# Shifts, key norms, scans and decays ahead of a chunked recurrence, rearranged over three engines

## The diff under test

A shift takes one VectorE step: ScalarE writes `(1 - mu) * p` to the destination beside the padded copy, and VectorE adds `mu` times the token before. ScalarE also makes the key product, its square and the gain mix. The key norms are summed for each token and head into 32 columns of one bank, rooted and inverted there, and spread to tiles by matmuls with a broadcast column. The running sums are one scan of 512 with a mask that restarts at each chunk. The decay of a token and that of the token before are two views of one tile with a column of padding for each chunk, instead of a subtraction and two exponentials. The fillers are 8 ahead of the recurrence instead of 32, and 16 instead of 10 for each tile behind it.

```diff
@@ -54,7 +54,8 @@
 HB = P // 2
 
 
-FILL_PREP = 32
+FILL_PREP = 8
+FILL_MEAN = 16
 
 
 WINDOW_CHUNK = (4, 4, 8, 8)
@@ -165,12 +167,11 @@
-        sgw = ar("sgw", 66.25, [P, RT, T])
+        sgw = ar("sgw", 66.125, [P, RT, T + NCH])
@@ -320,6 +322,26 @@
         def half(t, b, second):
 
             return t.rearrange("p (n s b) -> p n s b", s=2, b=b)[:, :, second, :]
+
+        def shift_to(l, m):
+
+            if m == M_WA:
+                return wa[:]
+            if m in (M_GL, M_GLV):
+                return gl_s[:, m - M_GL, :]
+            if m < M_K:
+                return qr[:, m - M_R, 1, :]
+            if m < M_V:
+                return k_f[:, m - M_K, :]
+            return ka_mix[(m - M_V) % 2][:] if l else v_f[:, m - M_V, :]
+
+        def by_chunk(t):
+
+            return t.rearrange("p (c t) -> p c t", c=NCH)
+
+        def decay_of(d, first):
+
+            return sgw[:, d, :].rearrange("p (c t) -> p c t", c=NCH)[:, :, first:first + P]
 
         block = ctx.enter_context(nc.Block())
@@ -642,8 +664,30 @@
                         close(name)
                 for m in range(M_K + 1, M_K + RT):
                     projection(("p", l, m), "w_in", l, m, h_in)
+                projection(("p", l, M_R), "w_in", l, M_R, h_in)
+                name = ("kk", l)
+                bank = begin(name, "aux")
                 for d in range(RT):
-                    ones_sum(("kk", l, d), tmp[:, d, :], K_HEADS, ("kksq_ready", (l, d)))
+                    pe.wait_ge(sem("kksq_ready"), count("kksq_ready", (l, d)))
+                    for c in range(NCH):
+                        o = 2 * (NCH * d + c)
+                        ins = pe.matmul(bank[:, o:o + 2], tmp[:, d, c * P:(c + 1) * P], kst[:, K_HEADS, 0:P:HEAD],
+                                        start=(o == 0), stop=(d == RT - 1), skip_group_check=True)
+                ins.then_inc(done_sem(name), 1)
+                close(name)
+                projection(("p", l, M_R + 1), "w_in", l, M_R + 1, h_in)
+                for d in range(RT):
+                    name = ("kki", l, d)
+                    bank = begin(name, "aux")
+                    pe.wait_ge(sem("kk_inverse"), count("kk_inverse", l))
+                    for c in range(NCH):
+                        for i in range(2):
+                            o = 2 * (NCH * d + c) + i
+                            ins = pe.matmul(bank[HEAD * i:HEAD * i + HEAD, c * P:(c + 1) * P],
+                                            kkr[:, o:o + 1].to_broadcast([P, HEAD]), kst[:, K_ID, :], start=True, stop=True)
+                    ins.then_inc(done_sem(name), 1)
+                    close(name)
+                for d in range(2, RT):
                     projection(("p", l, M_R + d), "w_in", l, M_R + d, h_in)
                 for d in range(RT):
                     projection(("p", l, M_V + d), "w_in", l, M_V + d, h_in)
@@ -658,7 +702,7 @@
                 for d in range(RT):
                     pe.wait_ge(*moved(("y", l, NCH - 1)))
                     ones_sum(("mean", l, d), qr[:, d, 1, :], K_HEADS)
-                    fill(10)
+                    fill(FILL_MEAN)
                     ones_sum(("var", l, d), yt[d % 2][:], K_HEADS, ("var_ready", (l, d)))
                     name = ("g", l, d)
                     bank = begin(name, "aux")
@@ -1039,10 +1083,40 @@
 
                 if n >= 2:
                     act.wait_ge(sem("ps_ready"), count("ps_ready", (l, order1[n - 2])))
+                if l and m >= M_V + 2 and m < M_V + RT:
+                    act.wait_ge(sem("v_mixed"), count("v_mixed", (l, m - M_V - 2)))
                 job = ("p", l, m)
                 act.wait_ge(*done(job))
-                af(zbuf[n % 2][:, ZPAD:ZPAD + T], bank_of(job)[:], ACT.Copy).then_inc(bank_read(job), 1)
+                ins = af(zbuf[n % 2][:, ZPAD:ZPAD + T], bank_of(job)[:], ACT.Copy)
+                ins.then_inc(sem("scalar_step"), 1)
+                act.wait_ge(sem("scalar_step"), passed("scalar_step"))
+                ins = af(shift_to(l, m), bank_of(job)[:], ACT.Copy, scale=omk[:, 8 + m:9 + m])
+                ins.then_inc(bank_read(job), 1)
                 act.wait_ge(bank_read(job), turn(job))
+
+            def key_parts(l, d):
+
+                if d >= 2:
+                    act.wait_ge(sem("ka_used"), count("ka_used", (l, d - 2)))
+                ins = af(ka_mix[d % 2][:], b_f[:, d, :], ACT.Identity, bias=omk[:, d:d + 1], scale=col1(l, "k_a", d))
+                ins.then_inc(sem("scalar_step"), 1)
+                act.wait_ge(sem("scalar_step"), passed("scalar_step"))
+                act.wait_ge(sem("ps_ready"), count("ps_ready", (l, M_K + d)))
+                af(qr[:, d, 0, :], k_f[:, d, :], ACT.Copy, scale=col1(l, "k_k", d)).then_inc(sem("scalar_step"), 1)
+                act.wait_ge(sem("scalar_step"), passed("scalar_step"))
+                af(tmp[:, d, :], k_f[:, d, :], ACT.Square, scale=col1(l, "k_k", d)).then_inc(sem("kksq_ready"), 1)
+                act.wait_ge(sem("kksq_ready"), passed("kksq_ready", (l, d)))
+
+            def decays(l, d):
+
+                act.wait_ge(sem("lcum_ready"), count("lcum_ready", (l, d)))
+                ins = af(decay_of(d, 0)[:, :, 0:1], by_chunk(sgw[:, d, 0:T])[:, :, HB - 1:HB], ACT.Exp, scale=EXP_MHALF)
+                ins.then_inc(sem("scalar_step"), 1)
+                act.wait_ge(sem("scalar_step"), passed("scalar_step"))
+                af(decay_of(d, 1), by_chunk(lcum[:, d, :]), ACT.Exp, scale=-EXP_MHALF).then_inc(sem("scalar_step"), 1)
+                act.wait_ge(sem("scalar_step"), passed("scalar_step"))
+                af(lcum[:, d, :], lcum[:, d, :], ACT.Exp, scale=EXP_MHALF).then_inc(sem("decay_ready"), 1)
+                act.wait_ge(sem("decay_ready"), passed("decay_ready", (l, d)))
 
             def block1(l):
                 if l == 0:
@@ -1058,7 +1132,7 @@
                 for d in range(RT):
                     job = ("zw", l, d)
                     act.wait_ge(*done(job))
-                    af(sgw[:, d, :], bank_of(job)[:], ACT.Sigmoid, bias=col1(l, "w0", d)).then_inc(bank_read(job), 1)
+                    af(sgw[:, d, 0:T], bank_of(job)[:], ACT.Sigmoid, bias=col1(l, "w0", d)).then_inc(bank_read(job), 1)
                     act.wait_ge(bank_read(job), turn(job))
                     job = ("za", l, d)
                     act.wait_ge(*done(job))
@@ -1075,30 +1149,22 @@
                 act.wait_ge(sem("scalar_step"), passed("scalar_step"))
                 af(gl_s[0:32, 1, :], gl_s[0:32, 1, :], ACT.Sigmoid).then_inc(sem("sgl_ready"), 1)
                 act.wait_ge(sem("sgl_ready"), passed("sgl_ready", l))
-                for n in range(3, 7):
-                    evac_shift(l, order1[n], n)
-
-                act.wait_ge(sem("lcum_ready"), count("lcum_ready", l))
+                for d in range(RT):
+                    evac_shift(l, order1[3 + d], 3 + d)
+                    key_parts(l, d)
+                    decays(l, d)
                 af(sscal[:], sscal[:], ACT.Exp, scale=-EXP_MHALF).then_inc(sem("scalar_step"), 1)
                 act.wait_ge(sem("scalar_step"), passed("scalar_step"))
-                for d in range(RT):
-                    root(("kk", l, d), tmp[:, d, :], 1.0, 3)
-                    af(sgw[:, d, :], sgw[:, d, :], ACT.Exp, scale=-EXP_MHALF).then_inc(sem("scalar_step"), 1)
-                    act.wait_ge(sem("scalar_step"), passed("scalar_step"))
-                    if d >= 2:
-
-                        act.wait_ge(sem("r_ready"), count("r_ready", (l, d - 2)))
-                    ins = af(e_neg[d % 2][:], lcum[:, d, :], ACT.Exp, scale=-EXP_MHALF)
-                    ins.then_inc(sem("scalar_step"), 1)
-                    act.wait_ge(sem("scalar_step"), passed("scalar_step"))
-                    ins = af(lcum[:, d, :], lcum[:, d, :], ACT.Exp, scale=EXP_MHALF)
-                    ins.then_inc(sem("decay_ready"), 1)
-                    act.wait_ge(sem("decay_ready"), passed("decay_ready", (l, d)))
-                    evac_shift(l, order1[7 + d], 7 + d)
-                for d in range(RT):
-                    evac_shift(l, order1[11 + d], 11 + d)
-
-                act.wait_ge(sem("r_ready"), count("r_ready", (l, RT - 1)))
+                evac_shift(l, order1[7], 7)
+                job = ("kk", l)
+                act.wait_ge(*done(job))
+                ins = af(kkr[:], bank_of(job)[:, 0:RT * NCH * 2], ACT.Sqrt, bias=eps[:, 3:4], scale=1.0)
+                ins.then_inc(bank_read(job), 1)
+                act.wait_ge(bank_read(job), turn(job))
+                for n in range(8, 15):
+                    evac_shift(l, order1[n], n)
+
+                act.wait_ge(sem("wkv_in"), count("wkv_in", l))
                 for c in range(NCH):
                     for i in range(3):
                         job = ("tok", l, c, i)
@@ -1547,6 +1613,8 @@
                 dve.wait_ge(sem("vector_step"), passed("vector_step"))
```

(123 more changed lines are left out.)

## The computation

```python
ps = token_shift(p[..., :N_SHIFT], mu_shift[l])      # p + mu * (p of the token before - p)
...
log_w = -jax.nn.softplus(-(w0 + jnp.tanh(wl) @ w_up)) - 0.5
decay = jnp.exp(-jnp.exp(log_w.astype(f32)))
a = jax.nn.sigmoid(a0 + al @ a_up)
g = jax.nn.sigmoid(gl) @ g_up
...
kk = heads(k * k_k)                                  # 8 heads of 64 features
kk = kk / jnp.maximum(jnp.sqrt(jnp.sum(kk * kk, axis=-1, keepdims=True)), 1e-12)
k = k * (1 + (a - 1) * k_a)
r_h, k_h, v_h, a_h, w_h = heads(r), heads(k), heads(v), heads(a), heads(decay)

y = wkv7_scan(r_h, w_h, k_h, v_h, kk, a_h)
mean = jnp.mean(y, axis=-1, keepdims=True)
var = jnp.mean(jnp.square(y - mean), axis=-1, keepdims=True)
y = (y - mean) * lax.rsqrt(var + EPS_GN)
```

## The kernel as it stood

| | |
|---|---|
| median of 3 runs | 4047.55 us (4045.89 to 4049.76) |
| profiled execution, its own time and its span | 4045.97 us, 4044.2 us |
| TensorE busy | 3757.4 us (93%) |
| VectorE busy | 1830.2 us (45%) |
| ScalarE busy | 829.1 us (21%) |
| GpSimd busy | 2247.9 us (56%) |
| mean granted TensorE clock | 0.966 of full speed |

### One profiled run, no edit

How to read it: one execution, slowest core, us unless ns; L and a number is a source line. 1 busy time by engine, 2 the same in 40 slices (tenths; PEclk the granted TensorE clock), 3 DMA queues, 4 the chain that set the end, 5 groups by cost and what they waited for, 6 DMA issues and landing times.

```text
span 4044.2 us, 52799 instructions
## 1 busy us (share of the span) xinstructions
PE 3757.4 (93%) x21204; PEld 3029.4 (75%) x21204; DVE 1830.2 (45%) x2504; ACT 829.1 (21%) x1286; POOL 2247.9 (56%) x2218
## 2 busy tenths in 40 slices
PE   5799899999799899999899999999998999999997
PEld 4577578887577578888787667888777776778886
DVE  5845564244954563123733545212365535542124
ACT  2221110002212110002421432000243225220002
POOL 4421667786421667774555345777644463557773
PEclk9899999999899999998999998999989999989998
DMA  4222344342122344332223222333222231323332
GB/s 183 78 68 84 120 150 143 117 154 79 59 64 79 123 154 123 97 97 66 73 79 110 63 82 80 95 98 97 94 63 69 75 115 50 105 71 98 97 97 68
DMA packets 192194, 386.06 MB, mean 95 GB/s; under 512 B 21456, under 2 KB 21584, under 8 KB 190288
## 3 DMA queue, kind: packets, MB, share of 16 engines
q1 hardware_dynamic: 169776, 338.24, 27.5%
q10 hardware_dynamic: 22176, 44.45, 3.2%
HBM read 361.64 MB, written 20.97 MB: 95 GB/s over the span
## 4 chain that ended last, share of the span: by engine, by line
PE 81%; DVE 13%; ACT 4%; issue 1%; DMA 1%; ACTq 0%; SPq 0%; DVEq 0%
PE psum L385 17%; PE psum L386 17%; PE psum L387 17%; PE psum L430 3%; PE psum L452 3%; PE psum L432 3%; PE psum L431 2%; PE psum L405 2%; PE psum L406 1%; PE psum L407 1%; PE psum L881 1%; PE psum L856 1%; DVE units L1733 1%; PE psum L538 1%; PE psum L528 1%
## 5 line engine op out<-in xcount | busy, mean ns | idle before, releaser
L2118 POOL TENSOR_SCALAR w_hi<-raw 128x512 fp32r<-128x512 f32 x1082 | 744.1, 688 | 1580.6 <-DMA raw<-weight_chunks 1578.6
L2120 POOL TENSOR_TENSOR w_lo<-raw,w_hi 128x512 fp32r<-128x512 f32 x1082 | 1468.1, 1357 | 90.2
L385 PE MATMUL psum<-in_hi,w_hi 128*128 128x512 f32 x1968 | 785.6, 399 | 30.7 <-ACT zbuf L1044 26.4
L386 PE MATMUL psum<-in_lo,w_hi 128*128 128x512 f32 x1968 | 769.5, 391 | 0.0
L387 PE MATMUL psum<-in_hi,w_lo 128*128 128x512 f32 x1968 | 768.9, 391 | 0.0
L385 PEld LDWEIGHTS psum<-in_hi,w_hi 128*128 128x128 f32 x1968 | 371.9, 189 | 124.0 <-ACT zbuf L1044 28.3
L386 PEld LDWEIGHTS psum<-in_lo,w_hi 128*128 128x128 f32 x1968 | 372.0, 189 | 84.2 <-issue 8.5
L387 PEld LDWEIGHTS psum<-in_hi,w_lo 128*128 128x128 f32 x1968 | 371.5, 189 | 77.9
L430 PE MATMUL psum<-in_hi,w_hi 128*128 128x512 f32 x576 | 262.8, 456 | 42.5 <-ACT gate_st L1018 33.0
L432 PE MATMUL psum<-in_hi,w_lo 128*128 128x512 f32 x576 | 229.3, 398 | 0.0
L431 PE MATMUL psum<-in_lo,w_hi 128*128 128x512 f32 x576 | 229.3, 398 | 0.0
(11 more groups left out here) (409 smaller groups left out, 6662.2 us busy)
## 6 DMA issues: line engine op xcount, KB each, us to landing
raw<-weight_chunks SPq DMA_DIRECT2D x1082, 256.0 KB, 2.6
ada_col<-ada_slabs SPq DMA_DIRECT2D x80, 512.0 KB, 4.2
spill<-gate_st ACTq DMA_DIRECT2D x56, 256.0 KB, 2.8
ada_at<-ada_slabs SPq DMA_DIRECT2D x8, 1024.0 KB, 15.7
gin<-spill ACTq DMA_DIRECT2D x32, 256.0 KB, 3.2
mgs<-spill ACTq DMA_DIRECT2D x32, 256.0 KB, 2.9
sml<-small ACTq DMA_DIRECT2D x4, 1024.0 KB, 6.2
spill<-nt ACTq DMA_DIRECT2D x16, 256.0 KB, 2.5
```

The source lines that it names most:

```text
L385: pe.matmul(bank[:], wh, hi[:, i, :], start=(i == 0), stop=False)
L386: pe.matmul(bank[:], wh, lo[:, i, :], start=False, stop=False)
L2118: ts(w_hi[:, slot, :], raw[:, slot, :], 1.0, 1.0, ALU.mult, ALU.mult).then_inc(sem("chunk_hi"), 1)
L2120: ins = tt(w_lo[:, slot, :], raw[:, slot, :], w_hi[:, slot, :].bitcast(F32), ALU.subtract)
```

## Timing with the edit

The edit saved 0.76% of the run time.

The changed kernel takes 4015.21 us (median of 4 runs, 4013.7 to 4025.62), the one before 4048.66 us (4045.89 to 4050.32). The ratio is 0.9924, with a 95% interval of 0.9906 to 0.9941: 33 us or 0.8% faster. The profiled execution has a span of 4013.0 us, against 4044.2 us.

The account below looks back on a forecast made before the run. VectorE was taken to bound the kernel ahead of each recurrence. Starting 43 us sooner, less 12 given back and 2 for small matmuls, gave 58 us over two blocks: 3990 us, 8 times in 10 between 3964 and 4018.

Parts of the forecast that it names:

- VectorE bounds the preparation: Ahead of the first block's recurrence, VectorE is the limit; TensorE is 23.4 us idle between 100 and 200 us.
- its work falls from about 100 to about 50 us: Ahead of the recurrence, VectorE's work per block, counted by the operations left, drops from about 100 to about 50 us.
- TensorE becomes the limit: Ahead of the recurrence, TensorE becomes the limit and most of 31 us of idle and slow clock goes; 24 us kept.
- the second block looks alike: The second block's preparation should behave like the first's, so 29 us a block gives 58 us for two.
- the recurrence starts 43 us sooner: In each block the recurrence starts about 43 us sooner, from 24 us of idle and slow clock and 19 us of filler.
- small matmuls, priced at 2 us a block: New small TensorE matmuls of the change cost 2 us a block, taken off the gain of 31 us.
- the head statistics absorb 7 of the 19 us of moved filler: Behind the recurrence, idle TensorE absorbs about 7 of 19 us of moved filler, limited by GpSimd; 12 us are given back.

## Looking back

### Why the direction was right and the size too large

**The main cause.** The kernel is 33 us faster (4048.66 to 4015.21 us) because VectorE, for which TensorE had to wait ahead of each recurrence, has less to do there: 103.9 us of work became 62.7 us in the first block and 118.6 us became 75.8 us in the second, and this preparation went from 129.9 to 92.1 us and from 138.5 to 104.8 us. With the fillers put back to their old places the changed kernel took 4015.08 us, so the gain is the shorter preparation and not the moved filler; there, with as much filler as before, TensorE's idle time in the two preparations fell from 54.7 to 25.6 us. The moved filler alone, in the kernel before, made it slower (4073.72 us). With every shift put back to two VectorE steps the kernel took 4039.67 us, with the key norms put back to whole tiles 4028.56 us: 24 and 13 us slower than with the whole change. The two add up to more than the gain, so they aren't shares of it. What the single scan, the padded decay and the key products moved to ScalarE give by themselves was not tried.

**That VectorE bounds the preparation: right.** With 24 blocks of filler taken from it in the kernel before, the preparation shrank by 10.5 us in the first block and by only 0.9 us in the second, and TensorE then waited 8.3 and 19.7 us for VectorE.

**That its work falls from about 100 to about 50 us: too optimistic.** It measured 62.7 us in the first block. The long scan takes 2.2 us, and the sum of three elements that now runs for each tile up to 1.1 us. If each step took the least time that its line shows anywhere in this trace, they would add up to about 43 us (an estimate); the last section shows a cause of such stretching.

**That TensorE becomes the limit, and that the second block looks alike: half right.** It held in the first block. In the second, which also mixes the values (12.3 us of VectorE between 960 and 1075 us, by the groups of the three mixing steps), TensorE still waits 10.6 us for VectorE's last product. The forecast read one block's rows and doubled them.

**That the recurrence starts 43 us sooner: nearly in the first block, not in the second.** It was 37.8 and 33.6 us. Of the 43 us, 24 were to come from idle time and slow clock and 19 from the filler; with the fillers put back the preparation was 19.8 and 12.8 us shorter than before the change. Of the small matmuls, priced at 2 us a block, the job that sums the key norms takes 4.8 us and the one that spreads them 3.7 us in the first block, where four sums took 5.1 us before: 3.4 us more. TensorE also waits 5.2 us for the last key's square, and part of the work behind that wait ran at the lower clock (0.73 granted in 100 to 125 us).

**That the head statistics absorb 7 of the 19 us of moved filler: wrong, and this is the step that failed most.** They took back 19.9 and 18.9 us, the whole price. The forecast took 7 us of idle TensorE in one stretch of 25 us as room. But most of that idle time lies behind the filler. TensorE's timeline of the kernel before (start us, us, instruction, idle before and its releaser):

```profile
468.32 2.08 PE L674 MATMUL psum<-zp,sml 128*128 128x512 f32 x2 [3.51 <-DVE qr L1675]
...
475.89 0.50 PE L430 MATMUL psum<-in_hi,w_hi 128*128 128x512 f32 x1 [2.16 <-ACT gate_st L1018]
```

There the pooling matmuls wait 3.5 us for VectorE's last tile, and the leftover filler 2.2 us until ScalarE has emptied its bank; the added filler stands ahead of both in TensorE's program, and in the changed kernel they still take 2.3 and 2.4 us. Over the whole stage of the first block TensorE was idle for 12.5 of 76.9 us before and for 15.3 of 96.8 us in the changed kernel. The waits that more filler did cover, some 3 us, came back as a wait of 3.9 us for GpSimd's weight split. With the added filler put behind the pooling instead, the kernel took 4018.66 us: neither place has slack.

In sum the first block gives 37.8 - 19.9 - 0.4 (recurrence) = 17.5 us and the second 33.6 - 18.9 - 0.8 = 13.9 us, against 29 us forecast for each; the whole was forecast at 58 us and measured 33, so that 4015 us lies close to the upper end of the stated range, 4018.

### What to carry to other kernels

Idle time in a stretch is room for filler only if it stands at the filler's place in the engine's own order and if the filler's buffers can be emptied there: here one bank, drained behind a wait for the very engine that was late, let 8 blocks through and held the rest until VectorE was done (a wait of 10.3 us). Shortening the engine that holds up a stage is worth what lies between it and the next limit, so price that limit for each repetition of the stage, not for one. And moving work out of a chain between two engines can lengthen the chain: here the norms of all tiles in one job brought a wait of 5.2 us for the last key's square, where the norms by tile had waited 3.4 us for the third.

### What the runs showed of the hardware

A VectorE step of three elements took up to 1.1 us. It runs eight times in the changed kernel; the two that met an idle GpSimd took 0.17 us, and the other six ended within 0.02 us of a GpSimd step that had started before them. Two of these six, in the timelines of VectorE and of GpSimd (start us, us, instruction):

```profile
96.03 1.14 DVE L1653 TENSOR_TENSOR sscal<-lcum,sgw 128x3 f32<-128x3 f32 x1
...
990.54 0.45 DVE L1653 TENSOR_TENSOR sscal<-lcum,sgw 128x3 f32<-128x3 f32 x1
```

```profile
95.54 1.61 POOL L2170 TENSOR_TENSOR w_lo<-raw,w_hi 128x512 fp32r<-128x512 f32 x1
...
989.92 1.06 POOL L2168 TENSOR_SCALAR w_hi<-raw 128x512 fp32r<-128x512 f32 x1
```

The ends are 97.17 and 97.15 us, 990.99 and 990.98 us. The Trainium skill, page "SBUF — State Buffer", section "SBUF: two separate sides", says that a VectorE operation with two SBUF inputs and a GpSimd operation that reads SBUF share a pair of ports under a lock: the one that starts first holds it for its whole instruction, and the other blocks fully. The trace agrees, by these ends. So a VectorE step with two inputs that is counted by its elements is underpriced wherever GpSimd splits weights. The scan of 512 likewise took between 1.2 and 2.2 us; 1.2 us was the one whose GpSimd neighbour started after it.
